# A transformer layer's out-projection: contraction in two halves, every pair by seven products, weight sums on GpSimd

**Trace summary.** The page is one execution under the profiler, slowest core; times in us unless marked ns, Lnnn a source line. Parts: engine busy times, 40 slices in busy tenths (PEclk is TensorE's granted clock), DMA queues, the critical chain, the costliest instruction groups (busy, mean ns, idle before and its releaser), DMA issues.

```text
span 1462.1 us, 18232 instructions
## 1 busy us (share of the span) xinstructions
PE 1428.9 (98%) x7098; PEld 1182.6 (81%) x7098; DVE 799.2 (55%) x1337; ACT 509.1 (35%) x922; POOL 115.3 (8%) x108
## 2 busy tenths in 40 slices
PE   9999999999999999999999998789999999999999
PEld 7888888888888877888888887556888788888887
DVE  3333241352524656555556867997788855555454
ACT  4550210303113232222225545895658411111111
POOL 1011000200201010000011123110000000000000
PEclk9999999999999999999999999999999999999999
DMA  9531231122132221222228521551011233333323
GB/s 350 229 102 58 101 115 43 43 64 94 45 113 77 76 87 51 80 80 86 80 88 316 174 77 59 135 151 48 1 51 66 79 109 108 108 115 95 94 85 117
DMA packets 57271, 147.97 MB, mean 101 GB/s; under 512 B 6480, under 2 KB 10576, under 8 KB 55920
## 3 DMA queue, kind: packets, MB, share of 16 engines
q1 hardware_dynamic: 46240, 102.26, 22.1%
q0 software_dynamic: 10816, 44.73, 8.5%
q10 hardware_dynamic: 144, 0.02, 0.0%
HBM read 118.14 MB, written 28.84 MB: 101 GB/s over the span
## 4 chain that ended last, share of the span: by engine, by line
PE 84%; DVE 8%; ACT 5%; issue 2%; POOL 1%; DMA 0%; ACTq 0%; DVEq 0%
PE ps L1935 25%; PE ps L1936 25%; PE ps L1937 25%; ACT a_p L1002 3%; PE ps L2225 2%; PE ps L2186 2%; PE ps L2206 1%; POOL rr L703 1%; PE ps L2192 1%; DVE ss L1618 1%; DVE u_fin L1631 1%; ACT b_pT L1021 1%; DVE u_out L1629 1%; PE ps L2231 0%; PE ps L2189 0%
## 5 line engine op out<-in xcount | busy, mean ns | idle before, releaser
L747 ACT ACTIVATE w_hi<-w_raw 128x1024 fp32r<-128x1024 f32 (+2 forms) x97 | 89.8, 926 | 461.8 <-PE ps L1937 426.6
L1935 PE MATMUL ps<-w_hi,h_hi 128*128 128x512 f32 x640 | 249.0, 389 | 0.6 <-DVE h_lo L1184 0.6
L1936 PE MATMUL ps<-w_lo,h_hi 128*128 128x512 f32 x640 | 249.0, 389 | 0.0
L1937 PE MATMUL ps<-w_hi,h_lo 128*128 128x512 f32 x640 | 249.0, 389 | 0.0
L1166 DVE TENSOR_TENSOR w_lo<-w_raw,w_hi 128x1024 fp32r<-128x1024 f32 x47 | 57.6, 1226 | 283.3 <-ACT w_hi L747 283.2
L1935 PE MATMUL ps<-h_hi,w_hi 128*128 128x512 f32 x416 | 162.4, 390 | 0.5 <-DVE w_rlo L1158 0.5
L1936 PE MATMUL ps<-h_lo,w_hi 128*128 128x512 f32 x416 | 161.9, 389 | 0.0
L1935 PEld LDWEIGHTS ps<-w_hi,h_hi 128*128 128x128 f32 x640 | 120.1, 188 | 25.6 <-DVE w_lo L1175 0.8
L1937 PEld LDWEIGHTS ps<-w_hi,h_lo 128*128 128x128 f32 x640 | 120.1, 188 | 25.1
L1936 PEld LDWEIGHTS ps<-w_lo,h_hi 128*128 128x128 f32 x640 | 120.1, 188 | 24.8
L1083 ACT ACTIVATE z_hi<-z 128x896 fp32r<-128x896 f32 (+1 forms) x64 | 53.2, 832 | 246.5 <-PE ps L1937 201.5
(11 more groups left out here) (338 smaller groups left out, 2637.6 us busy)
## 6 DMA issues: line engine op xcount, KB each, us to landing
w_raw<-in_w SPq DMA_DIRECT2D x65, 512.0 KB, 3.5
z<-in_w_out SPq DMA_DIRECT2D x64, 256.0 KB, 2.6
w_raw<-in_w_gate SPq DMA_DIRECT2D x48, 256.0 KB, 2.6
x_nat<-in_x POOLq DMA_DIRECT2D x8, 1024.0 KB, 9.4
gate_s<-gy POOLq DMA_DIRECT2D x32, 256.0 KB, 2.8
xq<-in_xT SPq DMA_DIRECT2D x32, 256.0 KB, 4.3
out_y<-xq SPq DMA_DIRECT2D x32, 256.0 KB, 3.3
x_raw<-in_xT SPq DMA_DIRECT2D x7, 1024.0 KB, 17.0
```

Of the source, the lines that this page charges most:

```text
L747: a.activation(w_hi[:, n % SPLIT, 0:wide], w_raw[:, n % RAW, 0:wide], ACT.Copy).then_inc(hi_ready, 1)
L1935: mm(out, a_hi, b_hi, start=start, stop=False)
L1936: mm(out, a_hi, b_lo, start=False, stop=False)
L1937: return mm(out, a_lo, b_hi, start=False, stop=stop)
```

**Timings so far.**

| what | value |
|---|---|
| time, median of 3 runs | 1464.48 us (1464.02 to 1464.95) |
| span of the profiled execution | 1462.1 us |
| PE busy | 1428.9 us (98%) |
| DVE busy | 799.2 us (55%) |
| ACT busy | 509.1 us (35%) |
| POOL busy | 115.3 us (8%) |
| load of one unit's weights (z<-in_w_out, 256 KB) | 2.6 us from issue to landing |
| load of a quarter of x (xq<-in_xT, 256 KB) | 4.3 us |
| store of a quarter of the output (out_y<-xq, 256 KB) | 3.3 us |

**Task.**

```python
def hybrid_layer(x, mem, positions, g_in, w_in, ..., w_o):
    h = rms_norm(x, g_in)
    proj = h @ w_in
    (a_q, a_k, a_v, a_gate, b_cq, b_ckv, b_kr, b_gate, m_q, m_gate) = jnp.split(proj, points, axis=-1)
    ...
    out_a = swa_sink_attention(qa, ka, va, a_sinks) * jax.nn.silu(a_gate)   # 1024 columns
    ...
    out_b = mla_attention(qb_nope, qb_rope, kb_nope, kb_rope, vb) * jax.nn.silu(b_gate)   # 512 columns
    ...
    out_m = memory_cross_attention(qm, km, vm) * jax.nn.silu(m_gate)   # 512 columns
    mixed = jnp.concatenate([out_a, out_b, out_m], axis=-1)
    return x + mixed @ w_o
```

**Modification.** The contraction is taken in two halves. Visits 0 to 7 go through K pairs 0 to 3 for all output columns, visits 8 to 15 through pairs 4 to 7. The first half adds x and stores its partial output in a DRAM scratch `y_s`; the second half loads it in the place of x. All units take seven products; the plain units are gone. The seven accumulators rotate over the eight PSUM banks. All combining of a visit now starts in its last unit. The sums of the weights are made on GpSimd instead of VectorE, and the sums and splits of the activations of pairs 4 to 7 move into the first half's visits. The diff, cut to its core:

```diff
--- before.py
+++ after.py
@@ -70,14 +70,11 @@
 BUILDS = (("sums", 0), ("sums", 1), ("sums", 2), ("turn", 0), ("turn", 1), ("turn", 2), ("sums", 3), ("turn", 3))
-NUNIT = KT // 2
-NBLOCK = 5
-NVISIT = D // (2 * P)
-NOUT = NVISIT * NUNIT
-ORDER = (0, 1, 5, 2, 4, 3, 6, 7)
-LAST = 3
-SUMS = (0, 4, 1, 2, 3)
-HALVES = ((0, 0), (0, 1), (4, 0), (1, 0), (1, 1), (2, 0), (2, 1), (4, 1), (3, 0), (3, 1))
+NPAIR = KT // 2
+OPV = NPAIR // 2
+NCOL = D // (2 * P)
+NVISIT = 2 * NCOL
+NOUT = NVISIT * OPV
 ZRING, HRING = 3, 2
 P1, P6, P5, P7, P2, P3, P4, PLAIN = range(8)
 LEFT = {P1: 0, P7: 1, P2: 2, P4: 3, P5: 4, P6: 5, P3: 6}
...
@@ -443,17 +448,20 @@
             return 32 * visit + 16
-        def out_summed(visit):
...
-        def out_drained(visit):
-            return 7 * NGV + 9 * visit
         def unit(c):
-            return ORDER[c % NUNIT]
+            return c // OPV // NCOL * OPV + c % OPV
+        DRAINS = (P6, P5, P7, P1, P7, P2, P3, P4)
+        NDRAIN = len(DRAINS) + 1
+        def drained_to(visit, p):
+            return NDRAIN * visit + len(DRAINS) - DRAINS[::-1].index(p)
+        def out_bank(visit, p):
+            return (7 * visit + p) % 8
         SPLIT_TILES = TT - 3
...
@@ -573,23 +581,23 @@
             sp.wait_ge(B.p_turned, len(BSTEPS))
             def load_z(c):
                 sp.wait_ge(w_used, CH_OUT + c - ZRING + 1)
-                if c % ZRING == 2:
-                    sp.wait_ge(M.gated, TT)
-                sp.dma_start(z[c % ZRING][:, 0:4, :], io["w_out"][c // NUNIT * NUNIT + unit(c)]).then_inc(w_loaded[c % ZRING], 16)
+                if c == 2:
+                    sp.wait_ge(B.pv, len(BSTEPS))
+                sp.dma_start(z[c % ZRING][:, 0:4, :], io["w_out"][c // OPV % NCOL * NPAIR + unit(c)]).then_inc(w_loaded[c % ZRING], 16)
             def quad(a, visit, q):
-                return a[2 * visit + q % 2, :, q // 2 * HALF:(q // 2 + 1) * HALF]
+                return a[2 * (visit % NCOL) + q % 2, :, q // 2 * HALF:(q // 2 + 1) * HALF]
             def load_xq(visit):
                 for q in range(4):
                     wait(sp, xq_moved[q], 32 * visit)
-                    sp.dma_start(xq[:, q, :], quad(io["xT"], visit, q)).then_inc(xq_moved[q], 16)
+                    sp.dma_start(xq[:, q, :], quad(io["xT"] if visit < NCOL else y_s, visit, q)).then_inc(xq_moved[q], 16)
             def store_y(visit):
                 for q in range(4):
-                    sp.wait_ge(drained, out_drained(visit) + 6 + q)
-                    sp.dma_start(quad(io["yT"], visit, q), xq[:, q, :]).then_inc(xq_moved[q], 16)
+                    sp.wait_ge(o_drained, NDRAIN * visit + 6 + q)
+                    sp.dma_start(quad(y_s if visit < NCOL else io["yT"], visit, q), xq[:, q, :]).then_inc(xq_moved[q], 16)
             for c in range(2):
                 load_z(c)
@@ -597,15 +605,15 @@
                 load_mq(t, t % 2)
             for c in range(2, NOUT):
                 load_z(c)
-                if c == 4:
+                if c == 3:
                     load_xq(0)
-                if c >= NUNIT and c % NUNIT == 3:
-                    store_y(c // NUNIT - 1)
-                if c >= NUNIT and c % NUNIT == 4:
-                    load_xq(c // NUNIT)
+                if c >= OPV and c % OPV == 2:
+                    store_y(c // OPV - 1)
+                if c >= OPV and c % OPV == 3:
+                    load_xq(c // OPV)
             store_y(NVISIT - 1)
             for q in range(4):
-                sp.wait_ge(xq_moved[q], xq_in(NVISIT) - 16)
+                sp.wait_ge(xq_moved[q], 32 * NVISIT)
         @block.gpsimd
...
@@ -726,6 +734,16 @@
             pool.wait_ge(B.p_turned, len(BSTEPS))
             pool.dma_start(mixed[:, AJ + BH:AJ + BH + 2, :], gate_s[AJ + BH:AJ + BH + 2].rearrange("j p s -> p j s")
                            ).then_inc(late_gates, 16)
+            for c in range(NOUT):
+                w11, w21, w22, w12, t1, t2, t4 = (z[c % ZRING][:, i, :] for i in range(7))
+                pool.wait_ge(w_loaded[c % ZRING], z_landed(c))
+                steps.did(g.tensor_tensor(t1, w12, w11, ALU.subtract))
+                steps.settle()
+                steps.did(g.tensor_tensor(t2, w22, t1, ALU.subtract))
+                steps.did(g.tensor_tensor(w12, w22, w12, ALU.subtract))
+                steps.settle()
+                g.tensor_tensor(t4, w21, t2, ALU.subtract).then_inc(z_made, 1)
         @block.scalar
...
@@ -1103,42 +1122,40 @@
                     nope_high(s // 8 + 1, (s % 8 - 2))
                 if s in (14, 15):
                     left_high(0, s - 14)
-                if s == 29:
-                    left_high(4, 0)
+                if s in (29, 30):
+                    left_high(1, s - 29)
             def ahead(c):
+                if c == 2:
+                    act.wait_ge(B.pv, len(BSTEPS))
                 if c in (2, 3):
-                    left_high(1, c - 2)
-                if c == 5:
-                    act.wait_ge(B.pv, len(BSTEPS))
+                    left_high(2, c - 2)
                 if c in (4, 5):
                     z_high(c - 4)
...
             act.wait_ge(M.pv, TT)
             for c in range(NOUT):
-                visit = c // NUNIT
+                visit = c // OPV
                 if 2 <= c + 1 < NOUT:
                     z_high(c + 1)
-                if c == 1:
-                    left_high(4, 1)
-                if c == 3:
-                    left_high(3, 0)
-                    left_high(3, 1)
-                if c in (3, 4):
-                    plain_high(2 * c + 6)
-                    plain_high(2 * c + 7)
-                if c % NUNIT == 6:
-                    act.wait_ge(summed, out_summed(visit) + 1)
+                if c % OPV == OPV - 1:
+                    act.wait_ge(o_summed, 6 * visit + 1)
                     wait(act, x_added, visit)
-                    a.activation(part_a[:], ps[:, P1, :], ACT.Copy).then_inc(p1_kept, 1)
+                    a.activation(part_a[:], ps[:, out_bank(visit, P1), :], ACT.Copy).then_inc(p1_kept, 1)
+                if c in (6, 14):
+                    for part in range(2):
+                        left_high(4 + c // 8, part)
+                if c in (29, 30):
...
-            def z_make(c):
-                if unit(c) >= NBLOCK:
-                    return
-                w = z[c % ZRING]
-                w11, w21, w22, w12, t1, t2, t4 = (w[:, i, :] for i in range(7))
...
@@ -1855,75 +1858,74 @@
                 m_tiles(i)
             gate(M, TT - 1, 1, TT // 2 - 1)
-            def partial_sums(visit):
+            def drain(visit, out, p, other):
+                if p == P4:
+                    dve.wait_ge(w_used, CH_OUT + OPV * (visit + 1))
+                else:
+                    dve.wait_ge(o_summed, 6 * visit + (P1, P6, P5, P7, P2, P3).index(p) + 1)
+                v.tensor_tensor(out, ps[:, out_bank(visit, p), :], other, ALU.add).then_inc(o_drained, 1)
+            def first_sums(visit):
+                at_ = NDRAIN * visit
                 dve.wait_ge(p1_kept, NGV + visit + 1)
-                dve.wait_ge(summed, out_summed(visit) + 2)
-                v.tensor_tensor(part_a[:], ps[:, P6, :], part_a[:], ALU.add).then_inc(drained, 1)
-                dve.wait_ge(drained, out_drained(visit) + 1)
-                dve.wait_ge(summed, out_summed(visit) + 3)
-                v.tensor_tensor(part_b[:], ps[:, P5, :], part_a[:], ALU.add).then_inc(drained, 1)
-                dve.wait_ge(summed, out_summed(visit) + 4)
-                v.tensor_tensor(part_a[:], ps[:, P7, :], part_a[:], ALU.add).then_inc(drained, 1)
+                drain(visit, part_a[:], P6, part_a[:])
+                dve.wait_ge(o_drained, at_ + 1)
+                drain(visit, part_b[:], P5, part_a[:])
+                drain(visit, part_a[:], P7, part_a[:])
                 dve.wait_ge(xq_moved[0], xq_in(visit))
-                v.tensor_tensor(xq[:, 0, :], ps[:, P1, :], xq[:, 0, :], ALU.add).then_inc(drained, 1)
-            def add_sums(visit):
-                dve.wait_ge(drained, out_drained(visit) + 2)
+                drain(visit, xq[:, 0, :], P1, xq[:, 0, :])
+                dve.wait_ge(o_drained, at_ + 2)
                 dve.wait_ge(xq_moved[1], xq_in(visit))
                 steps.did(v.tensor_tensor(xq[:, 1, :], part_b[:], xq[:, 1, :], ALU.add))
-                v.tensor_tensor(part_b[:], ps[:, P7, :], part_b[:], ALU.add).then_inc(drained, 1)
-                dve.wait_ge(drained, out_drained(visit) + 5)
+                drain(visit, part_b[:], P7, part_b[:])
+                dve.wait_ge(o_drained, at_ + 4)
+                drain(visit, xq[:, 0, :], P2, xq[:, 0, :])
+                steps.settle()
+                drain(visit, xq[:, 1, :], P3, xq[:, 1, :])
+            def last_sums(visit):
+                at_ = NDRAIN * visit
+                dve.wait_ge(o_drained, at_ + 5)
                 dve.wait_ge(xq_moved[2], xq_in(visit))
```

(195 more changed lines are left out.)

11 lines of the change are left out of this document (4 added, 7 removed).

**Outcome.** The edit cost 0.9% of the run time.

| kernel | median | range | runs |
|---|---|---|---|
| before | 1464.46 us | 1464.02 to 1464.95 | 4 |
| after | 1478.45 us | 1475.04 to 1479.54 | 4 |

The change makes the kernel slower, by 0.9%: the ratio of the times is 1.009, with a 95% interval of 1.0076 to 1.0104. The profiled execution has a span of 1477.7 us, 15.6 us more than before.

The account below looks back on a forecast made before the run. TensorE was taken to bound the stage. From 1464.5 us, 16.3 came off for fewer products and 3.1 (end), 3 (handovers) and 1 (splits) were added: 1455, likeliest 1454 us, range 1450 to 1464.

Parts of the forecast that it names:

- Fewer products, 16.3 us off the path: In TensorE's stage, two half visits have 56 products where a visit had 59; eight times three fewer save 16.3 us.
- A longer end, 3.1 us: After the last matmul, the last visit's VectorE operations end some 3.9 us later, where one of 0.69 us did; 3.1 us lost.
- Four weight sums on GpSimd, 2.0 to 2.5 us: Before a handover, GpSimd's sums at 128 columns take an estimated 0.4 to 0.6 us each, 2.0 to 2.5 us for four.
- The load of the handover unit's weights: Issued one unit earlier, it takes 2.6 us, perhaps 0.5 more behind the xq transfers.
- the sum's term of 3 us for fifteen handovers: At the steps between visits, 0.2 us lost each, 3 us in all, where it may be nothing or 8.
- About 1 us at the start of the second half: Where the second half of the contraction begins, the splits cost about 1 us more.
- The strongest way to the other side: GpSimd's four sums take 5.1 us, over a unit's 4.76, pacing all 64 units; about 1475 us; chance of slower 0.10.
- the margin at the handover: At the visit's last unit, weights are summed within half a microsecond of its start, on both sides; free only if by then.

Follow-up runs that it names:

- the fastest version: Changed kernel with stores and xq loads behind the handover weights and activation splits spread over two units after a handover; 1458.21 us, ratio 0.9959 to the kernel before.

**Why the prediction was wrong.**

The forecast was 1454 us, 1450 to 1464, faster with a chance of 0.82; the kernel took 1478.45 us. The main cause is the order in which SyncE issues its DMAs: the weights of the next visit's first unit stand right behind four loads of x or of the partial output, and land too late for the handover from visit to visit (a visit makes 256 output columns in four units of 4.76 us). With only that order changed the kernel took 1460.6 us, 17.9 us less. Point by point:

- *Fewer products, 16.3 us off the path.* Right. 72 matmuls at 0.2267 us are gone, and in the kernel whose DMAs were reordered the gain shows: 1460.6 us against 1464.3.
- *A longer end, 3.1 us.* Right: the end came 3.6 us after the last matmul's start before and 6.6 us after it now.
- *Four weight sums on GpSimd, 2.0 to 2.5 us.* Right where nothing disturbs them, 2.0 us for four operations of 0.46 us. Missed: beside VectorE's operations with two SBUF inputs one such operation took up to 2.39 us, 33.7 us in all over the stage. Most of that was hidden, but not all: at four of the thirteen late handovers the four sums took 3.4 to 4.6 us, and three of these four waits stay when the DMAs are reordered, 4.7 us in all. With VectorE's splits moved from beside the sums two of the three went; the time went from 1460.2 or 1460.6 to 1458.2 or 1459.0 us, which is not clear of the noise.
- *The load of the handover unit's weights takes "2.6 us for the load, perhaps 0.5 more behind the xq transfers".* This is the step that failed, and with it the sum's term of 3 us for fifteen handovers. At the two handovers that cost nothing the load took 2.8 and 3.2 us, as forecast. At twelve of the thirteen others it took 3.8 to 5.6 us, since four loads of 256 KB of x or of the partial output were issued in the 2.1 to 3.1 us before it, not 4.4 us. The weights were summed 1.1 to 3.7 us into the visit's last unit and not at its start, VectorE split them before it drained any accumulator, the bank of the next visit's second product came free up to 1.6 us late, and TensorE waited 16.7 us in 13 of the 15 handovers. With only the order of the DMA issues changed these waits fell to 4.7 us; with only the x loads put behind those weights the kernel took 1463.9 us, 14.6 us less than the change; with only the stores moved later and the loads left ahead of the weights 1505.6 us. So the cause is shown.
- *About 1 us at the start of the second half.* Too low: 1.0 us of waiting for the weights and 2.7 us for the split of the last pair's sums, 3.7 us. The sums of the last pair's activations and the splits of the last two pairs' fall on VectorE in units 29 to 34 of 64, around this place. A wait of 2.2 us stayed in the reordered kernel.
- *Not thought of: the clock.* TensorE was granted 1.2 GHz for 3.4 us twice in this stage, both times at the end of a wait of 1.5 us or just behind it, which costs 1.7 us each time. The reordered kernel, with a third of the waits, had two such stretches in one trace and one in another. The profiled execution of the kernel before, with 1.2 us of waits, had none; but other executions of it, of 1466.6 to 1467.0 us, show a mean clock of 0.997 or 0.998 where those under 1464.5 us show 0.998 to 1.000, and no trace tells where in them the clock fell. That the waits are the cause is read from their place and not tried by itself.
- *The strongest way to the other side* (GpSimd's operations as dear at 128 columns as at 512, pacing all units, about 1475 us) came near the measured time by luck: they did not cost that. With the weight sums back on VectorE the changed kernel took 1479.7 us, no better; with the DMAs in the better order, sums on VectorE cost 6 us more than sums on GpSimd (1466.6 against 1460.6 us); and the kernel before, with its sums moved to GpSimd, took 1465.8 us, only 1.5 us more.

The forecast named the margin at the handover, half a microsecond on either side, and then weighted it as if it would mostly come out well. It looked at when the load was issued and not at what was issued ahead of it: in the kernel before, the next weights were issued 3.0 to 3.7 us behind the last x load, so its median of 2.6 us said little of a place where they are issued 0.4 to 1.6 us behind it. What is still open is how the remaining 6 us or so of gaps in the fastest version, most of them at the start of the second half, could be closed; a fourth weight buffer was not tried.

**What to carry to other kernels.**

Take the latency of a load from what is in the queue ahead of it and not from the median of its kind: a load on which a handover hangs is issued before bulk transfers that have a whole unit to spare, even when they could go earlier. A DMA queue that stands at stores of late results also holds back the loads behind them. When a change shortens a cycle, look for the one point where all chains meet (here the last unit of a visit: weights, sums, splits, drains) and work out its latest input first. Work moved to GpSimd is to be kept from beside VectorE's operations on two SBUF tensors; beside drains from PSUM it runs undisturbed.

**What was not expected of the hardware.**

- GpSimd is held for the whole of a VectorE operation with two SBUF inputs, and not merely slowed: an operation of 0.46 us that began 0.08 us behind one of 2.28 us took 2.51 us. VectorE pays as well, less often: an add of 0.68 us took 1.38 us beside GpSimd. No VectorE operation that read PSUM disturbed GpSimd (53 of 53 at 0.45 to 0.47 us).
- TensorE's granted clock was halved for 3.4 us at the end of a wait of 1.5 us or just behind it two times in the changed kernel's stage, and was not behind five other waits of 1.5 us or more nor behind the one of 2.7 us. That the waits bring it is likely, not shown.
- A load of 256 KB took 2.7 to 3.2 us where the first of four others of its size was issued 4.4 us ahead of it, and 3.8 to 5.6 us where it was 2.1 to 3.1 us.
